# Gated sums for the down projection: formed from the loaded tiles on GpSimd, not spilled beside them

**Trace summary.** One profiled execution on the slowest core, in us unless ns is written; L12 is line 12 of the kernel. 1 busy time (PEld: TensorE's weight loads), 2 busy tenths in 40 slices (PEclk: granted clock), 3 DMA queues, 4 the chain that ended last, 5 costly groups with the idle time before them and its releaser, 6 DMA issues.

```text
span 3174.8 us, 39940 instructions
## 1 busy us (share of the span) xinstructions
PE 3087.5 (97%) x14482; PEld 2492.0 (78%) x14482; DVE 1611.4 (51%) x3210; ACT 365.1 (12%) x889; POOL 92.9 (3%) x144
## 2 busy tenths in 40 slices
PE   8999999999889999999999999999999999999998
PEld 7788887788546885777888888888888878888786
DVE  6899352354656435346444454444444465344434
ACT  3000121110542002120000000000000000000012
POOL 0000000100021000000000000000000000000011
PEclk9999999999999999999999999999999999999999
DMA  7222233340238214623232332323232235242322
GB/s 235 67 66 78 71 94 124 98 133 21 80 103 287 88 57 166 222 93 103 94 104 92 108 103 102 104 92 104 94 114 92 71 143 167 78 157 82 97 71 79
DMA packets 304103, 343.87 MB, mean 108 GB/s; under 512 B 12872, under 2 KB 280780, under 8 KB 301311
## 3 DMA queue, kind: packets, MB, share of 16 engines
q1 hardware_dynamic: 298234, 316.39, 30.9%
q0 software_dynamic: 5760, 26.03, 2.5%
HBM read 309.90 MB, written 41.66 MB: 111 GB/s over the span
## 4 chain that ended last, share of the span: by engine, by line
PE 77%; DVE 2%; ACT 1%; DMA 1%; issue 0%; DVEq 0%; SPq 0%; ACTq 0%
PE ps L1012 59%; PE ps L1367 6%; PE ps L983 2%; PE ps L1759 2%; PE ps L1604 2%; PE ps L1258 2%; PE ps L1406 1%; ACT xT_region_b L2054 1%; DMA weight_ring<-in_w_ffn_down 1%; PE ps L1394 0%; PE ps L1395 0%; PE ps L1450 0%; PE ps L1505 0%; PE ps L1336 0%; ACT xT_region_b L1868 0%
## 5 line engine op out<-in xcount | busy, mean ns | idle before, releaser
L1012 PE MATMUL ps<-xT_region_b,weight_ring 128*128 128x272 f32 x2752 | 650.2, 392 | 1.1 <-DVE weight_ring L2327 1.1
L1012 PEld LDWEIGHTS ps<-xT_region_b,weight_ring 128*128 128x128 f32 x2752 | 522.6, 190 | 109.0 <-issue 1.5
L1012 PE MATMUL ps<-region_f 128*128 128x272 f32 x1856 | 444.8, 392 | 0.0
L1012 PEld LDWEIGHTS ps<-region_f 128*128 128x128 f32 x1856 | 352.6, 190 | 72.7
L1012 PE MATMUL ps<-region_f,weight_ring 128*128 128x272 f32 x1184 | 283.7, 392 | 0.0
L988 PE MATMUL ps<-xT_region_b,weight_ring 128*128 128x272 f32 x1216 | 280.0, 393 | 1.6 <-ACT region_f L1868 1.0
L988 PEld LDWEIGHTS ps<-xT_region_b,weight_ring 128*128 128x128 f32 x1216 | 230.9, 190 | 49.5 <-issue 2.2
L1012 PEld LDWEIGHTS ps<-region_f,weight_ring 128*128 128x128 f32 x1184 | 224.9, 190 | 46.3
L1012 PE MATMUL ps<-xT_region_b,v_tok 128*128 128x272 f32 x928 | 222.5, 392 | 0.0
L1880 ACT ACTIVATE ext<-ps 128x272 f32<-128x272 f32 x84 | 33.4, 397 | 1587.9 <-PE ps L1012 1576.0
L1012 PEld LDWEIGHTS ps<-xT_region_b,v_tok 128*128 128x128 f32 x928 | 176.3, 190 | 36.4
(11 more groups left out here) (415 smaller groups left out, 3553.5 us busy)
## 6 DMA issues: line engine op xcount, KB each, us to landing
weight_ring<-in_w_ffn_gate SPq DMA_DIRECT2D x44, 1024.0 KB, 4.9
weight_ring<-in_w_ffn_up SPq DMA_DIRECT2D x44, 1024.0 KB, 5.1
weight_ring<-in_w_in SPq DMA_DIRECT2D x36, 1024.0 KB, 5.2
weight_ring<-in_w_ffn_down SPq DMA_DIRECT2D x32, 896.0 KB, 5.7
weight_ring<-in_w_out SPq DMA_DIRECT2D x16, 1024.0 KB, 5.1
gated_spill<-region_c SPq DMA_DIRECT2D x19, 544.0 KB, 5.4
weight_ring<-in_w_ffn_down SPq DMA_DIRECT2D x16, 640.0 KB, 4.7
region_f<-in_cache_k_cmp SPq DMA_DIRECT2D x64, 128.0 KB, 2.0
```

Source lines behind the costliest of these rows:

```text
L1012: mm = pe.matmul(prod(k, r), lhs[:, t, :], rhs[:, t, :], start=(t == 0), stop=(t == m - 1))
```

**Timings so far.**

| measured | before |
|---|---|
| time, median of 3 (lowest to highest) | 3175.49 us (3175.37 to 3176.46) |
| time of the profiled execution | 3176.46 us |
| its span in the trace | 3174.8 us |
| TensorE matmul busy | 3087.5 us, 97% |
| TensorE weight load busy | 2492.0 us, 78% |
| VectorE busy | 1611.4 us, 51% |
| ScalarE busy | 365.1 us, 12% |
| GpSimd busy | 92.9 us, 3% |
| granted TensorE clock, mean | 0.991 of full speed |
| mean DMA rate | 108 GB/s |
| read from and written to memory | 309.90 MB and 41.66 MB |

**Computes.**

```python
def conv_ffn(h, prev, w_gate, w_up, cw, cb, w_down):
    g = h @ w_gate
    ext = jnp.concatenate([prev, g], axis=1)
    a = jax.nn.silu(causal_dwconv(ext, cw, cb)) * (h @ w_up)
    return a @ w_down, ext[:, ext.shape[1] - (FFN_CONV_W - 1):]
```

**Patch.** Before, VectorE formed the three sums and the difference in each of the 22 gate-up steps, and the sums were spilled and loaded like the tiles. After it, VectorE does so in the three kept steps alone. In the other 19 it only gates the two tiles, and only the tiles are spilled and loaded. When the tiles of a part have landed, GpSimd forms that part's three sums and the difference with four instructions over all tiles of the part (7 or 5 x 272 elements in each partition). The sums now lie as three tiles instead of one with three columns of sums. TensorE waits for each by a semaphore of its own; all waits on the count of spills are lowered to one transfer for each step.

```diff
-        GSUMS = nc.dram_tensor("gated_sums_spill", (P, STEPS_GU * 3 * HALF), F32, kind="Internal").ap()
...
-        ATSUM = flat(RC, 2 * KEPT * TOK, KEPT, 3, HALF)
+        ATS = [flat(RC, 2 * KEPT * TOK + KEPT * HALF * s, KEPT, HALF) for s in range(3)]
...
-                part_sums.append(flat(at, to, n // 2, 3, HALF))
+                part_sums.append([flat(at, to + n // 2 * HALF * s, n // 2, HALF) for s in range(3)])
...
             def spill_gated(i):
-                sp.wait_ge(s_at, i * 7 + 7)
+                sp.wait_ge(s_ar, i * 3 + 3)
                 sp.dma_start(GATED[:, ds(i * (2 * TOK), 2 * TOK)], AT[:, 0:2, :].rearrange("p a t -> p (a t)")).then_inc(s_ast, 16)
-                sp.dma_start(GSUMS[:, ds(i * (3 * HALF), 3 * HALF)], ATSUM[:, 0].rearrange("p s t -> p (s t)")).then_inc(s_ast, 16)
...
                     if c == 0:
-                        sp.wait_ge(s_ast, X_DONE + 32 * (STEPS_GU - KEPT))
+                        sp.wait_ge(s_ast, X_DONE + 16 * (STEPS_GU - KEPT))
                     sp.wait_ge(s_prod, PRODUCTS * gd)
                     sp.dma_start(part_tiles[c + 1].rearrange("p a t -> p (a t)"), GATED[:, g0 * TOK:(g0 + m) * TOK]).then_inc(s_ald[c], 16)
-                    sp.dma_start(part_sums[c + 1].rearrange("p m s t -> p (m s t)"),
-                                 GSUMS[:, g0 // 2 * 3 * HALF:(g0 + m) // 2 * 3 * HALF]).then_inc(s_ald[c], 16)
...
-                    a_ready = [(s_ald[c - 1], X_DONE + 32)] * 6
+                    a_ready = [(s_ald[c - 1], X_DONE + 16)] * 2 + [(s_ats, 4 * (c - 1) + r) for r in (2, 3, 1, 4)]
...
+                if not kept:
+                    dve.tensor_tensor(a0, a0, FC[0], ALU.mult).then_inc(s_ar, 1)
+                    dve.wait_ge(s_fs, i * 2 + (2 * base + 2))
+                    dve.tensor_tensor(a1[:, hi], a1[:, hi], FC[1][:, hi], ALU.mult).then_inc(s_ar, 1)
+                    done(i, q, 6)
+                    dve.tensor_tensor(a1[:, lo], prod(1, 6), U3, ALU.add).then_inc(s_quad, 1)
+                    sums(i, q, 7)
+                    dve.tensor_tensor(a1[:, lo], a1[:, lo], FC[1][:, lo], ALU.mult).then_inc(s_ar, 1)
+                    return
...
+            for c in range(1, len(PARTS)):
+                at = part_tiles[c].rearrange("p (m j) t -> p j m t", j=2)
+                b11, b12, b21, b22 = [at[:, j, :, h * HALF:(h + 1) * HALF] for j in range(2) for h in range(2)]
+                t1, t2, t4 = part_sums[c]
+                pool.wait_ge(s_ald[c - 1], X_DONE + 16)
+                pool.tensor_tensor(t1, b12, b11, ALU.subtract).then_inc(s_ats, 1)
+                pool.wait_ge(s_ats, 4 * c - 3)
+                pool.tensor_tensor(t2, b22, t1, ALU.subtract).then_inc(s_ats, 1)
+                pool.tensor_tensor(b12, b22, b12, ALU.subtract).then_inc(s_ats, 1)
+                pool.wait_ge(s_ats, 4 * c - 2)
+                pool.tensor_tensor(t4, b21, t2, ALU.subtract).then_inc(s_ats, 1)
```

More of the change, by code:

```diff
@@ L629, in hybrid_step @@
         FSR = flat(RC, 0, FF, rows=18)
-        part_tiles, part_sums = [AT], [ATSUM]
+        part_tiles, part_sums = [AT], [ATS]
         for c, (_, n) in enumerate(PARTS):
@@ L645, in hybrid_step @@
         s_at = sem("ffn_products_gated")
+        s_ar = sem("gated_rows_ready")
+        s_ats = sem("gated_part_sums")
         s_ald, s_ast, s_fss = s_x[0:3], s_x[4], s_mst
@@ L1816, in _ @@
                 at = part_tiles[c].rearrange("p (m j) t -> p j m t", j=2)
-                a_sums = [part_sums[c][:, :, s, :] for s in range(3)]
                 if c == 0:
-                    a_ready = [(s_at, 7 * (STEPS_GU - 1) + r) for r in (1, 6, 5, 4, 2, 7)]
+                    a_ready = [(s_at, 7 * (KEPT - 1) + r) for r in (1, 6, 5, 4, 2, 7)]
                 else:
-                    a_ready = [(s_ald[c - 1], X_DONE + 32)] * 6
+                    a_ready = [(s_ald[c - 1], X_DONE + 16)] * 2 + [(s_ats, 4 * (c - 1) + r) for r in (2, 3, 1, 4)]
                 if c + 1 < len(PARTS):
@@ L1824, in _ @@
                         for k in range(2):
-                            strassen(i, gd + k, k, at[:, 0], at[:, 1], a_sums, a_ready, WS)
+                            strassen(i, gd + k, k, at[:, 0], at[:, 1], part_sums[c], a_ready, WS)
                     continue
@@ L1829, in _ @@
                         clear = late_turned(i - 1)[1] if i and k == 0 else None
-                        strassen(0, gd + 2 * i + k, k, at[:, 0], at[:, 1], a_sums, a_ready, WS, clear)
+                        strassen(0, gd + 2 * i + k, k, at[:, 0], at[:, 1], part_sums[c], a_ready, WS, clear)
                     pe.wait_ge(s_quad, PRODUCTS * (gd + 2 * i + 1))
@@ L3124, in gate_up @@
                 if kept:
-                    dve.wait_ge(s_ast, X_DONE + 32 * (STEPS_GU - KEPT))
+                    dve.wait_ge(s_ast, X_DONE + 16 * (STEPS_GU - KEPT))
                 elif type(i) is not int:
-                    dve.wait_ge(s_ast, i * 32 + X_DONE)
+                    dve.wait_ge(s_ast, i * 16 + X_DONE)
                 dve.tensor_tensor(a0[:, lo], prod(1, 1), X1, ALU.add).then_inc(s_quad, 1)
@@ L3135, in gate_up @@
                 dve.wait_ge(s_fs, i * 2 + (2 * base + 1))
-                t1, t2, t4 = [ATSUM[:, ds(i * 1, 1), s, :].rearrange("p o t -> p (o t)") if kept else ATSUM[:, 0, s, :] for s in range(3)]
-                it = 7 * base
+                if not kept:
[7 more added lines that the diff above has]
+                    return
+                t1, t2, t4 = [x[:, ds(i * 1, 1), :].rearrange("p o t -> p (o t)") for x in ATS]
                 dve.tensor_tensor(a0, a0, FC[0], ALU.mult).then_inc(s_at, 1)
-                dve.wait_ge(s_at, i * 7 + (it + 1))
+                dve.wait_ge(s_at, i * 7 + 1)
                 dve.tensor_tensor(t1, a0[:, hi], a0[:, lo], ALU.subtract).then_inc(s_at, 1)
@@ L3142, in gate_up @@
                 dve.tensor_tensor(a1[:, hi], a1[:, hi], FC[1][:, hi], ALU.mult).then_inc(s_at, 1)
-                dve.wait_ge(s_at, i * 7 + (it + 3))
+                dve.wait_ge(s_at, i * 7 + 3)
                 dve.tensor_tensor(a0[:, hi], a1[:, hi], a0[:, hi], ALU.subtract).then_inc(s_at, 1)
@@ L3149, in gate_up @@
                 dve.tensor_tensor(a1[:, lo], a1[:, lo], FC[1][:, lo], ALU.mult).then_inc(s_at, 1)
-                dve.wait_ge(s_at, i * 7 + (it + 6))
+                dve.wait_ge(s_at, i * 7 + 6)
                 dve.tensor_tensor(t4, a1[:, lo], t2, ALU.subtract).then_inc(s_at, 1)
```

**Outcome.** Slower: a run takes 0.65% more time than it did.

| measured | before | after |
|---|---|---|
| time, median (lowest to highest) | 3175.97 us (3175.37 to 3178.89) | 3197.24 us (3196.31 to 3198.40) |
| ratio to before, 95% interval | | 1.0065 (1.0048 to 1.0083) |
| profiled execution, its span | 3176.46, 3174.8 us | 3200.87, 3199.2 us |
| TensorE matmul busy | 3087.5 us | 3092.6 us |
| VectorE busy | 1611.4 us | 1613.9 us |

The kernel became 0.65% slower, some 21 us. VectorE is as busy as before, although 76 of its instructions are gone.

The account below looks back on a forecast made before the run. The prediction took TensorE to bound the kernel in the gate-up and down stages. A 3.1 us gap and 1.7 us of low clock would go, 4.8 us gained, giving 3170.9 us, range 3169.2 to 3174.0 us.

Parts of the forecast that it names:

- little contention: Late in the kernel VectorE's instructions took 0.442 us while GpSimd ran adds, so GpSimd's new adds should hardly disturb VectorE.
- the estimate of 5.5 us for an add of 1904 elements: GpSimd's new adds: 544 elements take up to 1.58 us, so 1904 take about 5.5 us, four some 22 us.
- The sum written down: Early down stage: 3.1 us of TensorE gap plus 1.7 us of low clock, 4.8 us gained, giving 3170.9 us.
- The rival of the prediction: GpSimd and VectorE collide through some 55 us of adds, weight sums late in every part, about 3183 us; chance slower 0.07.
- The wait of TensorE on down weights: Early down stage: 2.8 us of a 3.1 us gap; without the sums, weights land about 6 us sooner, closing it.
- The term for it and for the clock behind it: Early down stage: the 3.1 us gap goes, and 1.7 us from the 0.92 clock over 22 us, together 4.8 us.
- VectorE's 76 instructions fewer and the smaller spills: Gate-up steps: four instructions of about 0.44 us in each of 19, some 33 us, and spills, off the path; counted nothing.
- wait for the new sums: Down stage: GpSimd's sums end about 37 us into a first part of 76 us, so TensorE waits for none.

**Why the prediction was wrong.**

The prediction was 3170.9 us, no change beyond 0.2%; the measured time was 3197.24 us, 0.65% slower.

**The main cause** is that GpSimd's long adds hold up VectorE. With the twelve adds left out, the changed kernel took 3173.41 us, so they cost 23.8 us; beside the kernel before the loss is 21.3 us, since the rest of the change took some 2.6 us off. In the trace of the changed kernel, VectorE instructions with two SBUF inputs that usually take 0.44 to 0.81 us took up to 4.0 to 4.8 us while GpSimd ran adds of 4.2 to 4.8 us, and ended 0.3 to 0.7 us behind them. Those with one input in PSUM kept their 0.43 us. With fills in place of the adds, which write the same tiles and read nothing, the kernel took 3173.91 us and nothing was held. The Trainium skill, SBUF — State Buffer, section "Who interferes with whom", says that a VectorE instruction with two SBUF inputs contends with a GpSimd instruction that reads SBUF and not with one that only writes it, and that the contention is an exclusive lock in which issue order decides who blocks. The traces agree: 4.00 us beside an add of 4.30 us, 0.44 us beside the fills.

**The sum of the loss.** In the down stage TensorE waited 20.3 us for VectorE's weight sums, against 0.3 us without the adds: 20.0 us. Behind the two long waits (10.6 and 9.2 us) the granted clock was 0.50 (1.2 GHz), read over the 2.9 us after the first and the 4.7 us after the second: behind the first, six recorded matmuls took 3.06 us instead of 1.54; behind the second, ten took 4.87 and the next ten 3.06 instead of 2.46 each, together 4.5 us. The sum, 24.5 us, stands beside the 23.8 measured.

**The step that failed: "little contention".** The prediction put the cost of GpSimd's adds to VectorE, and so to TensorE, at nothing; it was 23.8 us. It took VectorE's 0.442 us in a late stretch, in which GpSimd also ran adds, as a sign that the two do not meet. It was a mean over the wrong instructions. In that trace the four instances lie at 3003.36, 3033.54, 3056.00 and 3081.60 us, and GpSimd's adds at 3016.2 to 3020.7 and 3062.9 to 3068.8 us: none of the four met an add. Those that did meet one were on record in the same trace. VectorE and GpSimd in order of time, kernel before:

```profile
3114.22 0.82 DVE L2366 TENSOR_TENSOR xT_region_b<-xT_region_b,ext 128x272 f32<-128x272 f32 x1
```

```profile
3113.40 1.34 POOL L3265 TENSOR_TENSOR scratch<-scratch,v_tok 128x544 f32<-128x544 f32 x1
```

The VectorE instruction, 0.44 us as a rule, started inside the add and took 0.82. A later one of the same line took 1.06 us (2.4 times the usual). With adds of 1.3 us the trace shows no wait of TensorE from it; with adds of 4.2 us it does.

The row from which the prediction sized the adds held the sign too: six GpSimd instructions with a mean of 1578 ns, beside 1336 ns for the seven of the same line and size that read `v_tok`. The six took 1.56, 1.34, 1.42, 1.78, 1.35 and 2.02 us. The longest started while a VectorE instruction with two SBUF inputs ran (kernel before):

```profile
3133.68 1.08 DVE L2338 TENSOR_TENSOR v_tok<-weight_ring,region_f 128x896 f32<-128x896 f32 x1
```

```profile
3133.94 2.02 POOL L3265 TENSOR_TENSOR scratch<-scratch,rstd 128x544 f32<-128x544 f32 x1 [16.23 <-ACT rstd L2258]
```

So the estimate of 5.5 us for an add of 1904 elements was too high: they took 4.2 to 4.8 us, and the four of the first part 17.3 us instead of 22. That did not matter for the outcome. The sum written down also gives 3170.7 us (3175.49 less 4.8), not 3170.9.

**Why the size of an add matters, and not only the sum of them.** While TensorE ran products that need no weight sum, it was covered: three products in a row, 4.3 us of matmuls in the first part (18 recorded) and 7.0 us in the third (30). In the first part four VectorE instructions with two SBUF inputs, one after the other, each waited for an add to end, the last three for nearly all of it, and TensorE was 10.6 us short. In the second part, where products are the longest and the adds shorter (3.1 to 3.3 us), three such instructions took 2.9 to 3.3 us and TensorE waited 0.2 us. With the adds cut into pieces of 272 elements, VectorE waited for one piece at a time, TensorE waited 1.9 us in all, and the kernel took 3173.99 us with all sums formed.

**The rival of the prediction** named this way of ending slower: GpSimd and VectorE in each other's way, weight sums late to TensorE, about 3183 us. The way was right, with a chance for slower of 0.07, and its size a third of the measured loss (7.5 of 21.3 us). No working stands beside its 3183 us. It had the weight sums late in every part; the long waits came in two, where VectorE instructions waited for one add after another, and the clock fell behind these waits.

**The steps that held in the main.** The wait of TensorE on down weights, 2.8 us behind bulk loads of 6664 KB, was gone in the changed kernel, in which no load of sums precedes those weights. The term for it and for the clock behind it, 4.8 us, was close: in the kernel before, with only that load of sums moved behind the weights, the time fell by 4.4 us to 3172.17, and the stretch behind the gap ran at the full clock instead of 0.92. VectorE's 76 instructions fewer and the smaller spills gained nothing visible: with the adds left out, the changed kernel took 3173.41 us, no less than the kernel before with the moved load. Nor did TensorE ever wait for the new sums: in the first part they were ready 31.5 us after the load was issued (2572.5 to 2604.0 us), of 90 us.

**What to carry to other kernels.**

Work that moves to GpSimd is not free because GpSimd is idle: where both of VectorE's inputs and GpSimd's input lie in SBUF, look at single instructions of the two that overlap in time, not at means over a stretch. If the work must go there, cut it into pieces about as long as a VectorE instruction (here 0.75 us each), or, which no run here tried, place it beside VectorE instructions that read PSUM. And ahead of a bulk load, ask which small load with an early reader is queued behind it; moving that one load took 4.4 us off the kernel before, while the three variants of the changed kernel without long adds took off 2.6 to 3.2 us, the same within their intervals.

**What the runs showed of the hardware that was not expected.**

- The hold is about as long as what is left of the other engine's instruction: 0.44 us became 4.00 us beside an add of 4.30 us that had 3.7 us left, and 1.18 us beside one that had 0.9 us left. The held instruction ended 0.3 us after the add where it usually takes 0.44 us, and 0.68 us after it where it usually takes 0.81. With both engines busy they took turns, one such instruction each: four held VectorE instructions sat out one of four adds each.
- It goes both ways. A GpSimd instruction of usually 1.34 us took 2.02 us when it started 0.26 us into a VectorE instruction of 1.08 us. Cut into seven pieces, one GpSimd add of 4.22 us took 5.31 us, most pieces undisturbed at 0.75 us; the next, of 4.30 us, took 6.95 us, with pieces of up to 1.09 us. So about 1.1 us of the added time comes with the pieces themselves, and the rest, some 1.6 us, fits waits for VectorE.
- GpSimd's f32 add took 1.34 us for 544 elements and 4.22 us for 1904, about 2.1 ns an element beyond a fixed 0.2 us (an estimate from these two). A fill of 1904 elements took 1.68 us.
- The bulk load of 3808 KB landed in 14.2 us with 2856 KB more behind it in the same queue, and in 14.1 us without.
